# Merging the 64-row halves and splitting the units into two waves in a triangular inverse on TensorE

### What is the reference?

```python
def step(state, inp):
    r_t, w_t, k_t, v_t, a_t, b_t = inp
    sa = jnp.einsum('bhij,bhj->bhi', state, a_t)
    state = (state * w_t[:, :, None, :] + sa[..., None] * b_t[:, :, None, :]
             + v_t[..., None] * k_t[:, :, None, :])
    return state, jnp.einsum('bhij,bhj->bhi', state, r_t)
```

### What does the change do?

The two 64x64 matmuls of a unit become one 128x128 matmul, over the whole matrix of the unit. The four units are cut into two waves of two, each with a PSUM bank of its own for X (`mix_bank2` or `3`) and one for the new blocks (`mix_bank0` or `1`), its own copy on ScalarE, its own masked copies on VectorE and its own semaphore counts. Both waves are issued in turn before the tick that fills the gap; the number of ticks stays.

```diff
--- before.py
+++ after.py
@@ -672,35 +672,31 @@
 
 
 
-                halves = (slice(0, CHUNK), slice(CHUNK, P))
-
-                def narrow(unit, half):
-
-                    at = HEAD * unit + half.start // 2
-                    return slice(at, at + CHUNK // 2)
-
-                wait_alone(pe, e["akv_out"], V)
                 for lv in range(1, LEVELS):
-                    wait_alone(pe, e["level_done"], LEVELS * n + lv)
-                    for unit in range(4):
-                        for half in halves:
-                            m = mm(packed(mb[2][half, narrow(unit, half)], lv), G[half, unit, 2, half],
-                                   blocks(TT[half, unit, 0, half], lv, 0), start=True, stop=True)
-                    m.then_inc(e["x_sum"], 1)
+                    for w in range(2):
+
+                        pe.wait_ge(e["level_done"], 2 * LEVELS * n + (2 if lv == 1 else 2 * lv - 1 + w))
+                        if lv == 1 and w == 0:
+                            pe.wait_ge(e["akv_out"], V)
+                        for unit in (2 * w, 2 * w + 1):
+                            at = HEAD * (unit % 2)
+                            m = mm(packed(mb[2 + w][:, at:at + HEAD], lv), G[:, unit, 2, :],
+                                   blocks(TT[:, unit, 0, :], lv, 0), start=True, stop=True)
+                        m.then_inc(e["x_sum"], 1)
                     fill(1)
-                    wait_alone(pe, e["x_out"], (LEVELS - 1) * n + lv)
-                    for unit in range(4):
-                        if lv < LEVELS - 1:
-                            for half in halves:
-                                mm(packed(mb[0][half, narrow(unit, half)], lv), TT[half, unit, 1, half],
-                                   blocks(X[half, unit, half], lv, 0), start=True, stop=True)
-                        for half in halves:
-                            m = mm(packed(mb[1][half, narrow(unit, half)], lv), X[half, unit, half],
-                                   blocks(TT[half, unit, 1, half], lv, 1), start=True, stop=True)
-                    m.then_inc(e["t_sum"], 1)
+                    for w in range(2):
+                        pe.wait_ge(e["x_out"], 2 * (LEVELS - 1) * n + 2 * lv - 1 + w)
+                        for unit in (2 * w, 2 * w + 1):
+                            at = HEAD * (unit % 2)
+                            if lv < LEVELS - 1:
+                                mm(packed(mb[w][:, at:at + HEAD], lv), TT[:, unit, 1, :],
+                                   blocks(X[:, unit, :], lv, 0), start=True, stop=True)
+                            m = mm(packed(mb[w][:, P + at:P + at + HEAD], lv), X[:, unit, :],
+                                   blocks(TT[:, unit, 1, :], lv, 1), start=True, stop=True)
+                        m.then_inc(e["t_sum"], 1)
                     fill(1)
 
-                wait_alone(pe, e["level_done"], LEVELS * (n + 1))
+                wait_alone(pe, e["level_done"], 2 * LEVELS * (n + 1))
                 for c in range(NCH):
                     u, rows = c // 2, slice(CHUNK * (c % 2), CHUNK * (c % 2) + CHUNK)
                     if c:
@@ -974,9 +970,11 @@
                 act.wait_ge(e["akv_sum"], V)
                 f(AKV[:, :, :].rearrange("p a b -> p (a b)"), mb[3][:, 0:256], ACT.Copy).then_inc(e["akv_out"], 1)
                 for lv in range(1, LEVELS):
-                    act.wait_ge(e["x_sum"], (LEVELS - 1) * n + lv)
-                    f(blocks(X[:, :, :], lv, 0), packed(mb[2][:, 0:256].rearrange("p (a b) -> p a b", a=4), lv),
-                      ACT.Copy).then_inc(e["x_out"], 1)
+                    for w in range(2):
+                        act.wait_ge(e["x_sum"], 2 * (LEVELS - 1) * n + 2 * lv - 1 + w)
+                        f(blocks(X[:, 2 * w:2 * w + 2, :], lv, 0),
+                          packed(mb[2 + w][:, 0:P].rearrange("p (a b) -> p a b", a=2), lv),
+                          ACT.Copy).then_inc(e["x_out"], 1)
                     if lv == 1:
                         finish(0)
                         step(4)
@@ -1257,19 +1255,23 @@
                 wait_alone(dve, e["tt_reset"], 8 * n + 8)
                 wait_alone(dve, e["n_turned"], V)
                 wait_alone(dve, e["gram_ready"], 4 * n + 4)
-                mask = lambda lv, j: packed(lvl[:, lv, j, :].unsqueeze(1).to_broadcast([P, 4, HEAD]), lv)
-                n_t = mb[2][:, :].rearrange("p (a b) -> p a b", a=4)
-                nc.vector.copy_predicated(blocks(TT[:, :, 0, :], 0, 0), mask(0, 0), blocks(n_t, 0, 0))
-                nc.vector.copy_predicated(blocks(TT[:, :, 1, :], 0, 1), mask(0, 1),
-                                          blocks(G[:, :, 2, :], 0, 1)).then_inc(e["level_done"], 1)
+                mask = lambda lv, j: packed(lvl[:, lv, j, :].unsqueeze(1).to_broadcast([P, 2, HEAD]), lv)
+                for w in range(2):
+                    us = slice(2 * w, 2 * w + 2)
+                    n_t = mb[2][:, 256 * w:256 * w + 256].rearrange("p (a b) -> p a b", a=2)
+                    nc.vector.copy_predicated(blocks(TT[:, us, 0, :], 0, 0), mask(0, 0), blocks(n_t, 0, 0))
+                    nc.vector.copy_predicated(blocks(TT[:, us, 1, :], 0, 1), mask(0, 1),
+                                              blocks(G[:, us, 2, :], 0, 1)).then_inc(e["level_done"], 1)
                 step(3)
                 for lv in range(1, LEVELS):
-                    wait_alone(dve, e["t_sum"], (LEVELS - 1) * n + lv)
-                    new = lambda j: packed(mb[j][:, 0:256].rearrange("p (a b) -> p a b", a=4), lv)
-                    if lv < LEVELS - 1:
-                        nc.vector.copy_predicated(blocks(TT[:, :, 0, :], lv, 0), mask(lv, 0), new(0))
-                    nc.vector.copy_predicated(blocks(TT[:, :, 1, :], lv, 1), mask(lv, 1),
-                                              new(1)).then_inc(e["level_done"], 1)
+                    for w in range(2):
+                        us = slice(2 * w, 2 * w + 2)
+                        wait_alone(dve, e["t_sum"], 2 * (LEVELS - 1) * n + 2 * lv - 1 + w)
+                        new = lambda j: packed(mb[w][:, P * j:P * j + P].rearrange("p (a b) -> p a b", a=2), lv)
+                        if lv < LEVELS - 1:
+                            nc.vector.copy_predicated(blocks(TT[:, us, 0, :], lv, 0), mask(lv, 0), new(0))
+                        nc.vector.copy_predicated(blocks(TT[:, us, 1, :], lv, 1), mask(lv, 1),
+                                                  new(1)).then_inc(e["level_done"], 1)
                     if lv == 1:
                         finish(0)
                         step(4)
```

### What does the profiler show before the change?

One profiled execution on the slowest core, in us unless ns is written; L12 is line 12 of the kernel. 1 busy time (PEld: TensorE's weight loads), 2 busy tenths in 40 slices (PEclk: granted clock), 3 DMA queues, 4 the chain that ended last, 5 costly groups with the idle time before them and its releaser, 6 DMA issues.

```text
span 2864.2 us, 54112 instructions
## 1 busy us (share of the span) xinstructions
PE 2745.1 (96%) x18139; PEld 2275.2 (79%) x18139; DVE 1788.8 (62%) x2832; ACT 1269.6 (44%) x2064; POOL 327.4 (11%) x448
## 2 busy tenths in 40 slices
PE   7999999998999999999889999999989999999997
PEld 6777777786888888888767777777868888888886
DVE  6666666657655656555676666666576565565655
ACT  5443443344444444444453444433544444444443
POOL 3211111112000000000132222221120000000002
PEclk9999999999999999999999999999999999999998
DMA  6333333343556556555433333332535565565553
GB/s 186 100 94 107 97 97 96 100 154 111 183 188 186 183 183 190 183 183 189 152 101 110 97 97 92 102 96 90 169 111 188 184 185 188 176 192 188 178 190 110
DMA packets 518316, 415.96 MB, mean 145 GB/s; under 512 B 19422, under 2 KB 515696, under 8 KB 518256
## 3 DMA queue, kind: packets, MB, share of 16 engines
q1 hardware_dynamic: 515888, 412.88, 46.7%
q0 software_dynamic: 2368, 2.32, 0.3%
HBM read 413.03 MB, written 2.10 MB: 145 GB/s over the span
## 4 chain that ended last, share of the span: by engine, by line
PE 88%; DVE 9%; issue 2%; ACT 1%; DMA 0%; DVEq 0%; POOL 0%; ACTq 0%; POOLq 0%; SPq 0%
PE gemm_bank L537 46%; PE gemm_bank L538 24%; PE gemm_bank L540 3%; PE mix_bank L687 2%; PE mix_bank L698 1%; DVE b_yo L1171 1%; PE mix_bank L695 1%; PE mix_bank L654 1%; DVE b_rn L1203 1%; PE mix_bank L716 1%; PE mix_bank L720 1%; DVE b_yo L1154 1%; PE mix_bank L730 1%; PE mix_bank L726 1%; PE mix_bank L708 1%
## 5 line engine op out<-in xcount | busy, mean ns | idle before, releaser
L537 PE MATMUL gemm_bank<-b_hT,b_whi 128*128 128x512 f32 x3420 | 1272.9, 411 | 27.2 <-DVE b_hT L1151 14.4
L1130 DVE TENSOR_TENSOR b_wlo<-b_raw,b_whi 128x1024 fp32r<-128x1024 f32 x745 | 907.9, 1232 | 500.1 <-ACT b_whi L887 498.1
L887 ACT ACTIVATE b_whi<-b_raw 128x1024 fp32r<-128x1024 f32 x777 | 806.8, 1056 | 489.1 <-PE gemm_bank L538 481.1
L538 PE MATMUL gemm_bank<-b_hT,b_wlo 128*128 128x256 f32 x3648 | 1017.2, 283 | 0.0
L537 PE MATMUL gemm_bank<-b_mT,b_whi 128*128 128x512 f32 x2400 | 857.0, 400 | 1.6 <-DVE b_yo L1136 1.6
L537 PEld LDWEIGHTS gemm_bank<-b_hT,b_whi 128*128 128x128 f32 x3420 | 646.7, 189 | 197.1 <-issue 41.0
L538 PE MATMUL gemm_bank<-b_mT,b_wlo 128*128 128x256 f32 x2560 | 706.6, 281 | 0.0
L538 PEld LDWEIGHTS gemm_bank<-b_hT,b_wlo 128*128 128x128 f32 x3648 | 694.1, 190 | 14.9 <-issue 5.3
L537 PEld LDWEIGHTS gemm_bank<-b_mT,b_whi 128*128 128x128 f32 x2400 | 450.8, 188 | 110.9 <-issue 3.5
L538 PEld LDWEIGHTS gemm_bank<-b_mT,b_wlo 128*128 128x128 f32 x2560 | 483.5, 189 | 7.1
L895 ACT ACTIVATE b_xl<-gemm_bank 128x256 f32<-128x256 f32 x389 | 127.8, 381 | 303.2 <-PE gemm_bank L540 297.7
(11 more groups left out here) (229 smaller groups left out, 2473.5 us busy)
## 6 DMA issues: line engine op xcount, KB each, us to landing
b_raw<-in_w_up SPq DMA_DIRECT2D x256, 512.0 KB
b_raw<-in_w_down SPq DMA_DIRECT2D x256, 512.0 KB
b_raw<-in_w_in SPq DMA_DIRECT2D x384, 256.0 KB
b_raw<-in_w_out SPq DMA_DIRECT2D x48, 512.0 KB
b_raw<-in_w_out SPq DMA_DIRECT2D x32, 256.0 KB
b_raw<-in_w_in SPq DMA_DIRECT2D x8, 512.0 KB
b_yo<-in_x SPq DMA_DIRECT2D x2, 1024.0 KB, 8.0
out<-b_raw SPq DMA_DIRECT2D x8, 256.0 KB, 2.0
```

The source lines that it names most:

```text
L537: mm(bank[b0 + b][:, :], whi[r][:, cols], pair, start=first, stop=False)
L538: m = mm(bank[b0 + b][:, 0:SEQ], wlo[r][:, cols], act[:, kt, 0, :], start=False, stop=False)
L887: f(whi[r][:, :], raw[r][:, :, :].rearrange("p a b -> p (a b)"), ACT.Copy).then_inc(hi_done, 1)
L1130: tt(wlo[r][:, :], flat(raw[r][:, :, :]), whi[r][:, :].bitcast(F32), ALU.subtract).then_inc(lo_done, 1)
```

### What were the times without the change?

| what | value |
|---|---|
| measured time, median of 3 | 2868.8 us (2866.18 to 2868.8) |
| the profiled execution's own time, and its span | 2866.18 us, 2864.2 us |
| PE busy (matmul) | 2745.1 us, 96% |
| DVE busy | 1788.8 us, 62% |
| ACT busy | 1269.6 us, 44% |
| chain of waits that ended last | PE 88%, DVE 9%, issue 2%, ACT 1% |
| mean granted TensorE clock | 0.988 of full speed |

### Faster or slower?

Change in run time: +0.76%.

The kernel became slower: 2890.0 us against 2868.8 us, a ratio of 1.0076 with a 95% interval of 1.0058 to 1.0093. The forecast was 2894 us in a range of 2874 to 2918 us.

What follows compares the result with a forecast made beforehand. TensorE was taken to bound the mixer. Matmuls of 11.8 us, ticks of 7.0 us and waits gave 18.8 to 20.4 us against 18.0, about 25 us more over 16 mixers: 2894 us, range 2874 to 2918 us.

Steps and rivals of the forecast that it cites:

- TensorE bounds the mixer and what the inverse loses goes into the total: Whole mixer: TensorE carries 88% of the chain, tick number fixed, so time changed inside the 18.0 us inverse reaches the total.
- 112 full-array instructions at 0.105 us make 11.8 us: Inverse of one mixer: 112 merged instructions replace 224, each at L668's rate of 0.105 us, 11.8 us.
- The 64x64 halves overlap on the array: Inverse before: sixteen small instructions take 0.65 us, 0.04 us each, because the two 64x64 halves overlap.
- Ten ticks at 0.70 us, and 0 to 1.6 us for waits and hand-overs: Inverse after: ten filler ticks take 7.0 us; twenty waits instead of ten, and engine hand-overs, add an estimated 0 to 1.6 us.
- The waves hide one copy, 0.78 us at the first level: First level of the inverse: TensorE waits for one 0.78 us VectorE copy; half would run under the second wave.
- The strongest way to the other side, merged matmuls at 0.08 us each: Inverse: merged matmuls at 0.08 us, copy waits stay removed; section 16 us, kernel about 2837 us; chance of faster 0.07.

### Why was the prediction right, and where its reasons were not?

The main cause: the number of weight columns sets the rate of a merged matmul, and it pays for 128 of them. Merged instructions start 0.112 us apart; the two 64x64 halves that one replaces start as a pair every 0.058 us. So half as many instructions make TensorE's work longer. With the waves in place, the merge took the kernel from 2844.1 us (waves, two 64x64 matmuls per unit) to 2890.0 us, 45.9 us or 2.9 us per mixer. In the chain of one inverse, with waves in both, the small matmuls went from 7.7 to 12.0 us and the ten ticks between them from 9.0 to 7.6 us. (The kernel with waves alone has its waits as instructions of their own; with the waits in that form too, the changed kernel took 2890.4 us.) The waves alone gave 23.8 us back (2867.9 to 2844.1 us), which leaves a slowdown of 22.1 us; 21.2 us were measured. The two differ only in the runs of the kernel before, whose times lie between 2864.6 and 2869.2 us. The split hangs on the order: the merge without waves cost 71.0 us, and the waves on top of it gave 48.9 us back.

- **TensorE bounds the mixer and what the inverse loses goes into the total.** This held. The inverse grew by 26.0 us over the 16 mixers, 0.2 us per mixer came back in the step from the matmuls ahead of it (L668), and the span grew by 22.3 us.

- **112 full-array instructions at 0.105 us make 11.8 us.** This held: X batches of eight took 0.84 us and two T instructions 0.22 us, 12.0 us in all (5 x 0.84 for X, 4 x 1.73 for T and 0.84 for the last T). The rate was taken from another matmul of the same form, and a form that matches in rows, weight columns and moving columns carries over. What sets it was not said there, only the form. With 32 moving columns instead of 64 the kernel took 2888.6 us and two instructions still 0.22 us, so the arithmetic does not set it; with 64 weight columns instead of 128 two took 0.12 us and the kernel 2853.3 us. That the columns act through their load is a reading: no run changed one without the other, but the loads of a batch follow one another at the same spacing as its matmuls. The Trainium skill ("TensorE: Matmul & The Clock Gate", section "LDWEIGHTS (loading the stationary operand)") gives a load P / 1.2 ns for P columns, whatever the number of rows. An estimate from it is 0.107 us for 128 columns and 0.053 us for 64; the traces are near it, with 0.105 to 0.112 us from one instruction to the next at 128 columns and 0.058 us at 64.

- **The 64x64 halves overlap on the array.** This held, and it is what the merge gave up. In a batch of T products a pair of halves, each in rows of its own, starts every 0.058 us in the kernel before. The 64x64 instructions of the first matmul behind the inverse (L716), which all lie in the same 64 rows, start 0.058 us apart one by one, and so do those with 64 weight columns and all 128 rows. So two halves pass in the time of one. Merged, the same unit pays for 128 columns at once.

- **Ten ticks at 0.70 us, and 0 to 1.6 us for waits and hand-overs.** The sum held, its parts did not: 19.64 less 12.0 and 7.0 leaves 0.64 us, and no wait is in it. The chain of the inverse holds no VectorE piece and no issue piece. Nearly all of the 0.64 us is in the ticks, which take 0.76 us each: the first of their four large matmuls takes 0.29 us and not 0.23 us. That the middle of an allowance made for waits fits is luck. The prediction also did not name what the ticks gained. Behind 64x64 matmuls the first matmul of a tick takes 0.43 us in the chain, behind merged ones 0.29 us, ten times per mixer: 1.4 us per mixer that the merge gave back. With weights of 128 rows by 64 columns it is 0.43 us again, so it goes with the shape. Entering the shape costs too: the first piece of four 64x64 instructions of a T batch takes 0.23 us, each later one 0.12 us. The Trainium skill ("TensorEngine Tiling (Array Packing)", "Key Properties") says that changing the tiling mode drains TensorE. These pieces agree, at 0.14 us for leaving the narrower shape and 0.11 us for entering it.

- **The waves hide one copy, 0.78 us at the first level.** The direction was right and the size, half of that copy, too small. The waves alone shortened the inverse by 1.31 us: 0.74 us at the first level and about 0.2 us at each of the next three. With the merge the copies would have shown far more: merged without waves the kernel took 2938.9 us, with 1.56 us per mixer of waits for VectorE.

- **The strongest way to the other side, merged matmuls at 0.08 us each.** It did not happen: no batch of the changed kernel took less than 0.105 us per instruction.

The total came within 4 us because the old inverse was measured as a whole, 18.0 us with all its waits and hand-overs, and the new one was built up from rates of the same forms. So the mis-sized savings of the waves did not enter the sum.

### What carries over to other kernels?

Before merging small matmuls into one that fills the array, compare what the weight columns cost: with 64 or 32 moving columns their number set the rate here, and halves in rows of their own passed side by side. Against it stands what each change between the narrow and the full array shape costs. Splitting a latency chain into two waves can pay without the merge: here the waves alone are 23.8 us faster than the kernel before, and the two parts of the change should have been judged apart. Take the price of a new instruction from an existing one of exactly its form, and the price of the old stage from its start to its end, not from its busy time.

### What did the hardware show beyond expectation?

Halving the moving columns of a 128x128 float32 matmul, from 64 to 32, left its rate at 0.105 to 0.112 us per instruction. Halving the weight columns brought it to 0.058 us, and halving the moving columns after that changed the rate no further. Two 64x64 instructions in different rows started as a pair every 0.058 us, two in the same rows 0.058 us apart. Leaving a narrower array shape (64x64 or 128x64) cost the next full-array matmul 0.14 us in the chain (0.43 us where 0.29 us stands behind full-array ones).
